# Later key/value pieces, the bank of the attended values, spaced transposes and copies on ScalarE, in an eight-core hybrid attention and convolution layer

## The chip, the cores and the metric

The kernel runs as one program on the 8 cores of one Trainium2 chip. Cores 0 to 3 are one die, cores 4 to 7 the other. The metric is the device time of the slowest core in microseconds (us), taken as the median of the runs. For the kernel before it is 655.01 us over 3 runs (653.58 to 655.18).

## The reference

One layer of a streaming encoder, for 512 prompt frames and for 64 new frames of a running stream with 1024 cached frames. Model width 2048, 8 heads of 128, convolution width 31:

```python
mod = einsum('bd,de->be', silu(c), w_ada) + b_ada            # 2048 x 6144
shift, scale, gate = split(mod, 3)
h = rmsnorm(x, norm_g) * (1 + scale) + shift
z = einsum('btd,de->bte', h, w_in)
q, k, v, f_logit, g_a, glu_in, g_b, m_a, m_b = split(z)
q, k = rmsnorm(q, q_g), rmsnorm(k, k_g)
attn = softmax(q @ k.T * scale + F_q - F_k, causal) @ v       # F: running sum of log forget gates
y_a = attn * silu(g_a)
u = glu_lin * sigmoid(glu_gate); cv = depthwise_causal(u, state, conv_w, conv_b)
y_b = silu(layernorm(cv)) * silu(g_b)
merged = sigmoid(m_a) * (y_a @ w_oa) + sigmoid(m_b) * (y_b @ w_ob)
y = x + gate * (merged @ w_out)
```

It returns y, and k, v, the log forget values and the last 30 convolution inputs of the new frames.

## The kernel before

**Split over the cores.** Seven cores take 74 prompt frames each as their own (the last of them in a window of 512 that ends there), the eighth the sample request. Every core computes the keys and values of its whole window of 512 and everything else for its own 74 rows (104 for the convolution input). So every core streams all weights from HBM.

**The stream.** `make_plan` (L95) writes out one list, `stream`, of pieces of weights, 512 KB each. A piece lands in one of 12 slots of `w_raw` (ring, L62) by a transfer that SP's queue issues when the piece 12 places earlier has been used (`wait_used`). ScalarE rounds it to `w_hi` (`hi`, L709), VectorE writes the remainder `w_lo` over it (`lo`, L901), and TensorE multiplies three products of the parts (`piece`, L1419). Matmuls take fp32r operands, so three of them make one precise product. The kinds of pieces are

- `ada` and `kv0`, index 0 to 79: the modulation and the first 7 key/value columns, not touched by the change;
- `chunk`: two rows of 128 by 512 columns of q, ga, gl, gg, gb, ma or mb, 6 matmuls of 512 columns (L1451). 8 of them make a chunk;
- `kv`: the keys or values of one head, half of the contraction, 24 matmuls (L1432). Two of them make one head's keys or values;
- `gate`: a row of the gate's modulation, which VectorE alone adds up (L914);
- `pa`, `pb` and `out`: the output projections, 6 matmuls each (L1468, L1481).

`mixed` (L113) puts the two halves of a head's keys or values and n gate pieces between the 8 pieces of a chunk (loop L129 to L132). The merge-gate chunks ma and mb follow without such company (L133). In this list the index of a piece is its place: q0 starts at 80, gl1 at 158, ma0 at 210, ma1 at 226, pa at 274, out at 306, the last is 337.

**Work beside the stream.** The plan also places stages at indices of the list, by an assumed time of 0.213 us for a matmul pass. `follows(us, n)` and `begins(us, n)` are the first index for which so much matmul time has passed. Each engine goes through the indices in order: it runs the stages at that index and then its share of the pieces 7 places ahead (`LEAD`), or 4 places ahead from ma0 on (`LEAD_M`). So a stage that waits holds up the splitting of the later pieces on its engine. For head t the stages are: squares of the keys (`k_square`, `k_square_low`), their sum by TensorE (`k_sum`, bank 7, `B_SS`), the root (`k_root`, ScalarE), `k_norm` and `k_join` (VectorE, `k_join` also waits for the transfer `past_k`), `scores` (TensorE, banks 4 to 6, `B_SC`), `score_max`, `exp` (ScalarE), the transpose of the values (`turn v`, TensorE into bank 3, `B_TURN`, read by `v_tok` on VectorE), `turn_probs` (TensorE), the copies into `p_t` (`probs_first` on ScalarE, `probs_second` on VectorE), `values` (TensorE, `B_AV`, which is bank 6), and `attend` (VectorE). `scores` waits for `attended, t` (L1361), since it writes the bank that `attend` reads. `keep_kv` (ScalarE) copies a finished key or value out of the one bank that all `kv` pieces use, so the next head's pieces wait for it (L1428); for values it also waits for `turn v` of the head whose buffer it takes. The other users of bank 3 are the transposes of q, u and gb; each turn waits until the one before it was read (L1306). GpSimd computes the convolution of half of the channels after each `conv_in` (L679, L685). After the last head come the layer norm of the convolution (`channel_tiles` to `conv_low`) and the transpose of the attended rows.

Of the kernel before, what the change touches and what calls it, by code (L numbers as in the profile page):

```python
# [34 lines left out]
H = 8  # L35
# [54 lines left out]
B_AV = B_SC + 2  # L90
# [4 lines left out]
def make_plan():  # L95
# [33 lines left out]
    for own, (h, v), n in ((("ga", 0), (3, 1), 4), (("gl", 0), (4, 0), 4), (("gg", 0), (4, 1), 4),  # L129
                           (("q", 1), (5, 0), 4), (("ga", 1), (5, 1), 4), (("gl", 1), (6, 0), 4),  # L130
                           (("gg", 1), (6, 1), 4), (("gb", 0), (7, 0), 4), (("gb", 1), (7, 1), 0)):
        stream += mixed(key_value(h, v), chunk(*own), n)  # L132
    stream += [u for c in range(KT // HC) for name in ("ma", "mb") for u in chunk(name, c)]  # L133
# [54 lines left out]
    for name, c in [u[1:3] for u in stream if u[0] == "chunk" and u[3] == 0]:  # L188
        n = where["chunk", name, c, PIECES - 1]
        if name == "q":  # L190
# [8 lines left out]
            at("dve", n + 1, "q_cols", c)  # L199
# [20 lines left out]
        if name in ("ma", "mb"):  # L220
            at("act", n + 1, "merge_gate", name, c)

    start, squares, b, d = first + 1, first + 1, bias, first
    kept = {}

# [8 lines left out]
    for t in range(H):  # L234
# [22 lines left out]
        n = max(begins(0, b), kept.get((t, 1), first), begins(5, d))  # L257
# [5 lines left out]
        at("act", n + 1, "probs_first", t)  # L263
        at("dve", n + 1, "probs_second", t)
# [5 lines left out]

    n = max(follows(3, d + 1), where["chunk", "ma", 0, 0])
# [3 lines left out]
    n = where["chunk", "ma", 1, 5]  # L275
# [56 lines left out]
CHUNKS = [u[1:3] for u in STREAM if u[0] == "chunk" and u[3] == 0]  # L332
TURNED = [s[1:] for n in range(STEPS) for s in PLAN["pe"].get(n, []) if s[0] == "turn"]
# [13 lines left out]
def build(nc, a, o):  # L347
    ctx = ExitStack()
    with ctx:
# [344 lines left out]
        def _(act):  # L694
# [65 lines left out]
            def stage(what, *arg):  # L760
# [17 lines left out]
                if what == "q_root":  # L778
# [6 lines left out]
                    act.activation(q_sum[:], q_sum[:], ACT.Exp, scale=-0.5).then_inc(q_rooted, 1)  # L785
                if what == "sigmoid":
# [59 lines left out]
                if what == "probs_first":  # L846
                    t, = arg
                    act.wait_ge(tr_done, t + 1)
                    if t:
                        act.wait_ge(av_done, t)  # L850
                    act.activation(p_t[:, 0:6].rearrange("p j q -> p (j q)"), ps[:, B_SC, 0:6 * OWN], ACT.Copy).then_inc(pt_ready, 1)
                if what == "attended_high":
# [19 lines left out]
                if what == "conv_high":  # L872
                    act.wait_ge(yb_ready, 1)
                    act.activation(yb_hi[:], cv[:], ACT.Copy).then_inc(yb_hi_ready, 1)
                if what == "merged_high":
# [12 lines left out]
        def _(dve):  # L888
# [116 lines left out]
            def stage(what, *arg):  # L1005
# [37 lines left out]
                if what == "q_cols":  # L1043

                    c, = arg
                    dve.wait_ge(turned, turn_done("q", c))
                    if c == 0:
                        dve.wait_ge(qgs_ready, 1)
                    dve.tensor_scalar(qn[:, HC * c:HC * (c + 1)].rearrange("p h q -> p (h q)"), ps[:, B_TURN, 0:HC * OWN], q_gs[:], None, ALU.mult).then_inc(qn_ready, 1)
                    dve.wait_ge(qn_ready, c + 1)  # L1050
                    dve.sem_inc(turn_read, 1)
# [15 lines left out]
                if what == "conv_in":  # L1067
# [8 lines left out]
                    dve.tensor_copy(tail[:, HC * c:HC * (c + 1)], ext[:, HC * c:HC * (c + 1), EXT - PADW:EXT]).then_inc(tail_ready, 1)  # L1076
# [43 lines left out]
                if what == "probs_second":  # L1120
# [5 lines left out]
                    dve.wait_ge(tr_done, t + 1)  # L1126
                    if t:
                        dve.wait_ge(av_done, t)
                    full = KEY_T - 7
# [479 lines left out]
```

## Time and profile before

| | |
|---|---|
| median of 3 runs | 655.01 us |
| the profiled execution's own time | 660.6 us |
| its slowest core, 5 | 658.9 us |
| its other cores | 648.2 to 654.4 us |
| HBM read | 190.62 MB a core |

An engine's busy time is the union of its instructions. "Idle before" is the time for which the engine had nothing to run just ahead of an instruction, and what ended it. TensorE is in order: an idle of its own while operands of the next piece stand ready is lost time, where nothing later waits for something else.

### The profile page before, as it was taken

The numbers are of one execution on the slowest core, as the hardware profiler recorded it, in microseconds if no ns is written. First come the engines' busy times: TensorE is split into PE (matmuls) and PEld (weight loads), VectorE is DVE, ScalarE is ACT, GpSimd is POOL, SyncE is SP. The second block draws the span as 40 slices with busy tenths as digits, with TensorE's granted clock in tenths as the row PEclk, the third lists the DMA queues.
The fourth block names the chain that finished last, engine by engine and source line by source line (L and its number), as shares of the span: only waits on it lengthen the run. The fifth ranks groups of instructions, "written<-read, shape, count | busy, mean of one in ns | idle before, by whom it ended". The sixth has DMA issues, their size and how long they took to land.

```text
span 658.9 us, 8482 instructions; the slowest of 8 cores (648.2 to 658.9 us)
## 1 busy us (share of the span) xinstructions
PE 601.9 (91%) x3138; PEld 400.2 (61%) x3138; DVE 471.9 (72%) x515; ACT 364.5 (55%) x443; POOL 172.2 (26%) x147
## 2 busy tenths in 40 slices
PE   5469999999999799889979999999989899799986
PEld 4136566667576577567747786776556556456553
DVE  3423343338477767778789877978889798998895
ACT  5323333338456645544654465665867986665663
POOL 2000000000000000089999202999980000200000
PEclk9659999999999899979979999999999999899999
DMA  8999999999799899969987898977998999999993
GB/s 239 307 333 310 328 328 320 332 322 314 236 285 305 254 277 272 314 205 263 282 301 218 281 338 255 321 263 232 310 315 281 334 340 312 340 332 309 338 332 112
DMA packets 56937, 192.53 MB, mean 292 GB/s; under 512 B 9966, under 2 KB 10350, under 8 KB 56383
## 3 DMA queue, kind: packets, MB, share of 16 engines
q1 hardware_dynamic: 56896, 191.99, 92.2%
q8 instruction: 25, 0.41, 0.3%
q14 instruction: 16, 0.13, 0.1%
HBM read 190.62 MB, written 1.34 MB: 291 GB/s over the span
## 4 chain that ended last, share of the span: by engine, by line
PE 45%; DMA 25%; POOL 12%; DVE 9%; ACT 4%; issue 3%; SPq 2%; POOLq 0%; ACTq 0%; DVEq 0%
DMA w_raw<-in_w 21%; PE ps L1451 14%; PE ps L1432 9%; POOL acc L685 6%; POOL taps L679 6%; PE ps L1276 6%; PE ps L1468 5%; DVE w_lo L901 5%; DMA x_t<-in_x 2%; ACT w_hi L709 2%; PE ps L1481 2%; PE ps L1372 2%; PE ps L1247 2%; DMA past_k<-in_past_k 1%; PE ps L1388 1%
## 5 line engine op out<-in xcount | busy, mean ns | idle before, releaser
L901 DVE TENSOR_TENSOR w_lo<-w_raw,w_hi 128x1024 fp32r<-128x1024 f32 (+1 forms) x242 | 317.3, 1341 | 102.0 <-ACT w_hi L709 100.9
L709 ACT ACTIVATE w_hi<-w_raw 128x1024 fp32r<-128x1024 f32 (+1 forms) x242 | 248.1, 1049 | 148.9 <-DMA w_raw<-in_w 100.9
L679 POOL TENSOR_TENSOR taps<-ext,conv_w 128x296 f32<-128x296 f32 x62 | 76.9, 1242 | 322.2 <-DVE ext L1073 317.7
L1451 PE MATMUL ps<-w_hi,h_hi 128*74 128x512 f32 (+1 forms) x288 | 115.4, 401 | 2.9 <-DVE w_lo L901 2.8
L1451 PE MATMUL ps<-w_lo,h_hi 128*74 128x512 f32 (+1 forms) x288 | 112.7, 391 | 0.0
L1451 PE MATMUL ps<-w_hi,h_lo 128*74 128x512 f32 (+1 forms) x288 | 112.6, 391 | 0.0
L685 POOL TENSOR_TENSOR acc<-taps,acc 128x296 f32<-128x296 f32 x58 | 85.0, 1465 | 0.0
L1432 PE MATMUL ps<-h_hi,w_hi 128*128 128x512 f32 x144 | 58.5, 407 | 3.6 <-ACT kv_raw L817 3.6
L1451 PEld LDWEIGHTS ps<-w_hi,h_hi 128*74 128x74 f32 (+1 forms) x288 | 42.7, 148 | 29.8 <-DVE w_lo L901 9.0
L1432 PE MATMUL ps<-h_lo,w_hi 128*128 128x512 f32 x144 | 57.6, 400 | 0.0
L1432 PE MATMUL ps<-h_hi,w_lo 128*128 128x512 f32 x144 | 57.3, 398 | 0.0
L1451 PEld LDWEIGHTS ps<-w_lo,h_hi 128*74 128x74 f32 (+1 forms) x288 | 42.7, 148 | 23.3
L1451 PEld LDWEIGHTS ps<-w_hi,h_lo 128*74 128x74 f32 (+1 forms) x288 | 42.8, 149 | 19.4
L1247 PE MATMUL ps<-w_raw,c_pad 128*32 128x256 f32 x512 | 40.2, 432 | 13.4 <-DMA w_raw<-in_w 12.1
L1276 PE MATMUL ps<-h_hi,w_hi 128*128 128x512 f32 x112 | 46.4, 415 | 0.0
L1276 PE MATMUL ps<-h_lo,w_hi 128*128 128x512 f32 x112 | 44.2, 395 | 0.0
L1276 PE MATMUL ps<-h_hi,w_lo 128*128 128x512 f32 x112 | 44.0, 393 | 0.0
L914 DVE SCALAR_TENSOR_TENSOR gate_acc<-w_raw,c_silu,gate_acc 128x1024 f32<-128x1024 f32 x30 | 41.9, 1396 | 0.0
L1247 PEld LDWEIGHTS ps<-w_raw,c_pad 128*32 128x32 f32 x512 | 13.9, 117 | 37.8 <-DMA w_raw<-in_w 25.2
L747 ACT ACTIVATE x_t<-x_t,shift_s,scale_c 128x448 f32<-128x448 f32 x16 | 12.1, 758 | 42.4 <-DVE scale_c L958 42.4
L1432 PEld LDWEIGHTS ps<-h_hi,w_hi 128*128 128x128 f32 x144 | 28.0, 194 | 10.1 <-issue 4.1
L1432 PEld LDWEIGHTS ps<-h_hi,w_lo 128*128 128x128 f32 x144 | 28.0, 195 | 6.1
(189 smaller groups left out, 734.5 us busy)
## 6 DMA issues: line engine op xcount, KB each, us to landing
w_raw<-in_w SPq DMA_DIRECT2D x322, 512.0 KB, 9.5
w_raw<-in_w_kv SPq DMA_DIRECT2D x16, 448.0 KB, 11.7
past_v<-in_past_v SPq DMA_DIRECT2D x8, 576.0 KB, 7.4
x_t<-in_x SPq DMA_DIRECT2D x4, 1024.0 KB, 11.3
past_k<-in_past_k SPq DMA_DIRECT2D x8, 512.0 KB, 8.8
x_own<-in_x_own SPq DMA_DIRECT2D x4, 128.0 KB
out_y<-y_out SPq DMA_DIRECT2D x4, 128.0 KB
ext<-in_state SPq DMA_DIRECT2D x1, 416.0 KB, 10.1
```

The source lines that it names most:

```text
L679: pool.tensor_tensor(taps[:, w % 2], ext[:, four, w:w + OWN], conv_w[:, four, w:w + 1].broadcast_to([P, HC, OWN]), ALU.mult).then_inc(conv ...
L685: pool.tensor_tensor(acc[:] if w < W else cv[:, four], taps[:, (w - 1) % 2], acc[:] if w > 1 else conv_w[:, four, W:W + 1].broadcast_to([P ...
L709: act.activation(w_hi[:, s % PARTS, 0:w], w_raw[:, n % RING, 0:w], ACT.Copy).then_inc(hi_ready, 1)
L901: dve.tensor_tensor(w_lo[:, n % RING, 0:w], w_raw[:, n % RING, 0:w], w_hi[:, s % PARTS, 0:w].bitcast(F32), ALU.subtract).then_inc(lo_ready, 1)
L914: ins = dve.scalar_tensor_tensor(out=dst, in0=w_raw[:, n % RING], scalar=c_silu[:, k:k + 1], in1=dst, op0=ALU.mult, op1=ALU.add)
L1247: mm = pe.matmul(ps[TC * j:TC * (j + 1), B_SS, 0:2 * P], c_pad[:, CK * q + kk], w_raw[:, n % RING, 2 * P * j:2 * P * (j + 1)], start=(q == ...
L1276: mm = pe.matmul(ps[:, j], w[:, P * j:P * (j + 1)], x[:, k], start=(k == 0 and m == 0), stop=(k == KT - 1 and m == 2))
L1372: mm = pe.matmul(ps[0:OWN, b, 0:n], qn[:, t], past_k[:, at - WIN:at - WIN + n] if at else kn[:], start=False, stop=True)
L1432: mm = pe.matmul(ps[:, B_KV], w[:, P * kk:P * (kk + 1)], x[:, k], start=(k == 0 and m == 0), stop=(k == KT - 1 and m == 2))
L1451: mm = pe.matmul(ps[0:WIN - first, chunk_bank(name, c)], x[:, k, first:WIN], w[:, CW * kk:CW * (kk + 1)], start=(k == 0 and m == 0), stop= ...
L1468: mm = pe.matmul(ps[0:OWN, 2 * (j % 2) + b], x[:, k], w[:, CW * kk:CW * (kk + 1)], start=(k == 0 and m == 0), stop=(k == H - 1 and m == 2))
L1481: mm = pe.matmul(ps[0:OWN, B_F + j % 2], x[:, k], w[:, CW * kk:CW * (kk + 1)], start=(k == 0 and m == 0), stop=(k == KT - 1 and m == 2))
```

## The change

- The keys/values of heads 6 and 7: (6,1) goes from chunk gg1 to gb0, (7,0) from gb0 to gb1, and (7,1) from gb1 to the pair ma0 and mb0. Chunks from gl1 on have 3 gate pieces instead of 4, 4, 4 and 0.
- `B_AV` is bank 7, that of the key sums, instead of bank 6. `scores` no longer waits for `attended`; `k_sum` waits for the `attend` of all `values` before it in the order, `values` for the read of all sums before it and for the previous `attend`. `k_sum` waits for the logarithm (`k_logged`) and no longer for the exponential behind it.
- The first value transpose is placed at index `first + 12` (92 instead of 102), and no `turn v` within 4.5 us of planned matmul time behind another turn.
- `q_cols`, the tail copy of `conv_in`, the two small copies into `p_t` and `gate_row` go from VectorE to ScalarE.
- Merge gates of ma1 and later follow the last `values`; the layer norm's start follows the last `attend` too.

```diff
-B_AV = B_SC + 2
+B_AV = B_SS
...
+    for own, keys, n in ((("ga", 0), (3, 1), 4), (("gl", 0), (4, 0), 4), (("gg", 0), (4, 1), 4),
+                         (("q", 1), (5, 0), 4), (("ga", 1), (5, 1), 4), (("gl", 1), (6, 0), 3),
+                         (("gg", 1), None, 3), (("gb", 0), (6, 1), 3), (("gb", 1), (7, 0), 3)):
+        stream += mixed(keys and key_value(*keys), chunk(*own), n)
+    stream += mixed(key_value(H - 1, 1), chunk("ma", 0) + chunk("mb", 0), 0)
+    stream += [u for c in range(1, KT // HC) for name in ("ma", "mb") for u in chunk(name, c)]
...
-            at("dve", n + 1, "q_cols", c)
+            at("act", n + 1, "q_cols", c)
...
             at("dve", n + 1, "conv_in", c)
+            at("act", n + 2, "conv_tail", c)
...
+    chunk_turns = sorted(n for n, said in stages["pe"].items() for s in said if s[0] == "turn")
...
-        n = max(begins(0, b), kept.get((t, 1), first), begins(5, d))
+        n = max(begins(0, b) if t else first + 12, kept.get((t, 1), first), begins(5, d))
+        for m in chunk_turns:
+            if m <= n < follows(4.5, m):
+                n = follows(4.5, m)
         pe(n, 0.5, "turn", "v", t)
...
-        at("act", n + 1, "probs_first", t)
-        at("dve", n + 1, "probs_second", t)
+        at("act", n + 1, "turned_probs", t)
+        at("dve", n + 1, "probs_inverse", t)
...
+    for name, c in [u[1:3] for u in stream if u[0] == "chunk" and u[3] == 0 and u[1] in ("ma", "mb")]:
+        at("act", max(where["chunk", name, c, PIECES - 1] + 1, d + 2 if c else 0), "merge_gate", name, c)
...
-    n = where["chunk", "ma", 1, 5]
+    n = max(where["chunk", "ma", 1, 5], follows(3, d + 1))
     at("dve", n, "channel_tiles", 0)
...
-        at("dve", n + 1, "gate_row", j)
+        at("act", n + 1, "gate_row", j)
...
+SUMMED = [s for n in range(STEPS) for s in PLAN["pe"].get(n, []) if s[0] in ("k_sum", "values")]
+VALUES_BEFORE_SUM = [len([s for s in SUMMED[:SUMMED.index(("k_sum", t))] if s[0] == "values"]) for t in range(H)]
+SUMS_BEFORE_VALUES = [len([s for s in SUMMED[:SUMMED.index(("values", t))] if s[0] == "k_sum"]) for t in range(H)]
...
-                if what == "probs_first":
+                if what == "turned_probs":
...
+                    act.activation(p_t[:, 6:6 + full].rearrange("p j q -> p (j q)"), ps[:, B_SC + 1, 0:full * OWN], ACT.Copy).then_inc(pt_ready, 1)
+                    act.activation(p_t[0:LAST_T, KEY_T - 1], ps[0:LAST_T, B_SC + 1, full * OWN:(full + 1) * OWN], ACT.Copy).then_inc(pt_ready, 1)
...
             def channel_sum():
+                pe.wait_ge(attended, H)
...
                 if what == "k_sum":
-                        pe.wait_ge(root_ready, t)
+                        pe.wait_ge(k_logged, t)
+                    if VALUES_BEFORE_SUM[t]:
+                        pe.wait_ge(attended, VALUES_BEFORE_SUM[t])
...
                 if what == "scores":
-                        pe.wait_ge(attended, t)
...
                 if what == "values":
+                    pe.wait_ge(k_logged, SUMS_BEFORE_VALUES[t])
+                    if t:
+                        pe.wait_ge(attended, t)
```

The waits of pa and pb for the merge gates are taken from the banks that these then use; the banks themselves come out of the same rotation, which now starts two chunks later.

## Rows read from the trace of the kernel before

**Rows 1.** The page of core 5: busy us, share of the span, instructions.

```profile
PE 601.9 (91%) x3138; PEld 400.2 (61%) x3138; DVE 471.9 (72%) x515; ACT 364.5 (55%) x443; POOL 172.2 (26%) x147
```

**Rows 2.** One of the cores: span and mean granted clock.

```profile
core 6: 654.4 us, clock 0.971
```

**Rows 3.** Busy time by stretch, core 5; the last three numbers: clock, DMA, GB/s.

```profile
165.00:476.00 311.00, 296.77 (x1442) 210.88 (x1434) 243.77 (x249) 174.70 (x209) 148.56 (x115) 0.97 0.90 274
...
476.00:549.00 73.00, 68.93 (x309) 41.83 (x309) 66.06 (x62) 57.28 (x69) 14.83 (x10) 1.00 0.97 320
549.00:649.00 100.00, 93.06 (x397) 55.46 (x396) 89.26 (x87) 66.04 (x66) 4.53 (x1) 0.98 0.98 322
...
615.00:630.00 15.00, 13.62 (x59) 7.87 (x56) 12.74 (x12) 10.61 (x11) 0.00 (x0) 1.00 1.00 343
```

**Rows 4.** TensorE's waits, core 5, 165 to 476 us: us, times, longest.

```profile
PE ps L1369 <- DVE y_a L1139: 5.6, 2, 4.6
PE ps L1320 <- DVEq L1075: 4.7, 2, 3.3
PE ps L1432 <- ACT kv_raw L817: 3.6, 1, 3.6
```

**Rows 5.** The same of core 6, 165 to 476 us.

```profile
PE ps L1369 <- DVE y_a L1139: 3.0, 2, 2.5
PE ps L1432 <- ACT kv_raw L817: 2.5, 1, 2.5
```

**Rows 6.** Busy time in stretches at a granted clock of 0.50: three of core 5, two of core 6.

```profile
219.80:223.20 3.40, 3.40 (x8) 2.71 (x9) 2.60 (x3) 3.40 (x4) 0.00 (x0) 0.50 0.97 270
281.30:288.00 6.70, 5.47 (x15) 4.51 (x16) 5.06 (x7) 4.88 (x6) 5.34 (x7) 0.50 0.89 276
339.30:346.00 6.70, 4.62 (x9) 1.94 (x10) 4.26 (x5) 2.33 (x2) 6.47 (x5) 0.50 0.77 275
...
220.80:224.10 3.30, 3.02 (x7) 2.47 (x8) 2.46 (x3) 2.74 (x4) 0.00 (x0) 0.50 0.95 281
282.20:285.50 3.30, 3.13 (x10) 2.65 (x11) 1.09 (x3) 2.77 (x4) 3.08 (x5) 0.50 0.92 317
```

**Rows 7.** Timeline of VectorE, core 5, around the longest wait: start, us, instruction.

```profile
320.66 0.78 DVE L1105 TENSOR_TENSOR kn<-kn,past_k 128x448 f32<-128x448 f32 x1 [4.14 <-DMA past_k<-in_past_k]
...
331.78 5.21 DVE L901 TENSOR_TENSOR w_lo<-w_raw,w_hi 128x1024 fp32r<-128x1024 f32 x3
...
340.90 0.33 DVE L1139 SCALAR_TENSOR_TENSOR y_a<-ps,stat_inv,y_a 74x128 f32<-74x128 f32 x1
```

**Rows 8.** VectorE's splitting with GpSimd at work (285 to 366 us), then without (366 to 405).

```profile
L901 DVE TENSOR_TENSOR w_lo<-w_raw,w_hi 128x1024 fp32r<-128x1024 f32 x25 | 40.8, 1656 | 3.7 <-ACT w_hi L709 3.6
...
L901 DVE TENSOR_TENSOR w_lo<-w_raw,w_hi 128x1024 fp32r<-128x1024 f32 x14 | 17.2, 1233 | 4.7 <-ACT w_hi L709 4.7
```

**Rows 9.** Groups by shape: busy us, mean ns.

```profile
L1320 PE MATMUL ps<-ident,kv_raw 128*128 128x128 f32 x32 | 5.4, 294 | 4.7 <-DVEq L1075 4.7
...
L1379 PE MATMUL ps<-ident,probs 74*128 74x74 f32 x64 | 5.4, 227 | 0.0
...
L1130 DVE COPY p_t<-ps 128x148 f32<-128x148 f32 x8 | 2.3, 288 | 0.6 <-PE ps L1379 0.6
...
L807 ACT ACTIVATE gb_t<-ps 128x296 f32<-128x296 f32 x2 | 0.8, 418 | 4.7 <-PE ps L1325 4.7
```

**Rows 10.** Timeline of ScalarE, core 5: start, us, instruction.

```profile
205.05 1.28 ACT L700 ACT_TABLE_LOAD   x1
206.34 0.60 ACT L793 ACTIVATE z_sig<-ps 74x512 f32<-74x512 f32 x1
...
219.04 0.58 ACT L817 ACTIVATE kv_raw<-ps 128x512 f32<-128x512 f32 x1
```

**Rows 11.** TensorE's waits, core 5, 476 to 549 us.

```profile
PE ps L1451 <- DVE w_lo L901: 2.7, 7, 1.3
PE ps L1329 <- DVE ch_sum L1149: 1.4, 1, 1.4
```

More of the change, by code:

```diff
@@ L128, in make_plan @@
     later_keys = HEADS0 + 1
[L129 to L133, printed above, removed]
+    for own, keys, n in ((("ga", 0), (3, 1), 4), (("gl", 0), (4, 0), 4), (("gg", 0), (4, 1), 4),
[4 more added lines that the diff above has]
+    stream += [u for c in range(1, KT // HC) for name in ("ma", "mb") for u in chunk(name, c)]
     stream += [(name, j, r) for j in range(KT // HC) for name in ("pa", "pb") for r in range(H // CK)]
@@ L785, in stage @@
                     act.activation(q_sum[:], q_sum[:], ACT.Exp, scale=-0.5).then_inc(q_rooted, 1)
+                if what == "q_cols":
+                    c, = arg
+                    act.wait_ge(turned, turn_done("q", c))
+                    act.wait_ge(qgs_ready, 1)
+                    act.activation(qn[:, HC * c:HC * (c + 1)].rearrange("p h q -> p (h q)"), ps[:, B_TURN, 0:HC * OWN], ACT.Identity, scale=q_gs[:]).then_inc(qn_ready, 1)
+                    act.wait_ge(qn_ready, c + 1)
+                    act.sem_inc(turn_read, 1)
+                if what == "conv_tail":
+                    c, = arg
+                    act.wait_ge(u_ready, c + 1)
+                    act.activation(tail[:, HC * c:HC * (c + 1)], ext[:, HC * c:HC * (c + 1), EXT - PADW:EXT], ACT.Copy).then_inc(tail_ready, 1)
                 if what == "sigmoid":
@@ L850, in stage @@
                         act.wait_ge(av_done, t)
+                    full = KEY_T - 7
                     act.activation(p_t[:, 0:6].rearrange("p j q -> p (j q)"), ps[:, B_SC, 0:6 * OWN], ACT.Copy).then_inc(pt_ready, 1)
+                    act.activation(p_t[:, 6:6 + full].rearrange("p j q -> p (j q)"), ps[:, B_SC + 1, 0:full * OWN], ACT.Copy).then_inc(pt_ready, 1)
+                    act.activation(p_t[0:LAST_T, KEY_T - 1], ps[0:LAST_T, B_SC + 1, full * OWN:(full + 1) * OWN], ACT.Copy).then_inc(pt_ready, 1)
                 if what == "attended_high":
@@ L874, in stage @@
                     act.activation(yb_hi[:], cv[:], ACT.Copy).then_inc(yb_hi_ready, 1)
+                if what == "gate_row":
+                    c, = arg
+                    act.wait_ge(gate_summed, c + 1)
+                    act.activation(gate_row[:, CW * c:CW * (c + 1)], ps[0:OWN, B_F + c % 2], ACT.Copy).then_inc(gate_ready, 1)
                 if what == "merged_high":
@@ L1042, in stage @@
                     dve.sem_inc(chunk_read, 1)
[L1043 to L1051, printed above, removed]
                 if what == "attn_gate":
@@ L1075, in stage @@
                     dve.sem_inc(turn_read, 1)
-                    dve.tensor_copy(tail[:, HC * c:HC * (c + 1)], ext[:, HC * c:HC * (c + 1), EXT - PADW:EXT]).then_inc(tail_ready, 1)
                 if what == "conv_gate":
@@ L1119, in stage @@
                                       ALU.add).then_inc(turn_read, 1)
-                if what == "probs_second":
+                if what == "probs_inverse":
                     t, = arg
@@ L1164, in stage @@
                     dve.tensor_tensor(yb_lo[:], cv[:], yb_hi[:].bitcast(F32), ALU.subtract).then_inc(yb_lo_ready, 1)
-                if what == "gate_row":
-                    c, = arg
-                    dve.wait_ge(gate_summed, c + 1)
-                    dve.tensor_copy(gate_row[:, CW * c:CW * (c + 1)], ps[0:OWN, B_F + c % 2]).then_inc(gate_ready, 1)
                 if what == "merge":
@@ L1457, in piece @@
                     if r == 0:
+                        if j < 2:
+                            pe.wait_ge(m_ready, max([i - GATED + 1 for i, c in enumerate(CHUNKS) if i >= GATED and chunk_bank(*c) == 2 * j + b], default=1))
                         if j == 0:
-                            pe.wait_ge(m_ready, 2 * KT // HC - 2 + b)
                             pe.wait_ge(yb_lo_ready if b else ya_lo_ready, 1)
-                        if j == 1:
-                            pe.wait_ge(m_ready, 2 * KT // HC)
                         if j >= 2:
```

8 lines of the change are left out of this document (removed).

## The prediction

> **What bounds the kernel now.** I read the page's busy times first, then busy time by stretch, then TensorE's waits, then the granted clock. TensorE is busy for 91% of the span, VectorE for 72%, ScalarE for 55% [rows 1]. By stretch there are two kernels in one. From 165 to 476 us (index 80 to 225, where keys, values and heads run beside the stream) TensorE is busy for 296.8 of 311 us, and the DMA moves 274 GB/s, while it reaches 343 in its best 15 us [rows 3]. So here TensorE sets the pace and the DMA has slack: 311 x 274 = 85.2 MB would take 248 us at 343, 63 us less. From 476 us on the DMA moves 320 and 322 GB/s at a share of 0.97 and 0.98 [rows 3]. 73 x 320 + 100 x 322 = 55.6 MB, which at 343 need 162 us of the 173: 11 us of slack, and TensorE's own busy time is 162 too. This part is bounded by both almost equally. Its 309 matmuls in 68.93 us are 0.223 us each [rows 3]: 1.34 us for a chunk piece, 5.4 for a `kv` piece. I use these below.
>
> In the first part all that TensorE loses are three kinds of wait: 5.6 us at the scores for `attend`, 4.7 us at value transposes for a reader of bank 3 (3.3 and 1.4), 3.6 us at a `kv` piece for `keep_kv` [rows 4]. After the long ones the clock stands at 0.50, that is 1.2 instead of 2.4 GHz, for 3.4, 6.7 and 6.7 us [rows 6]. A busy matmul engine at half clock loses half of its busy time: (3.40 + 5.47 + 4.62) / 2 = 6.7 us. Core 5 so loses 13.9 + 6.7 = 20.6 us. Core 6 waits 3.0 + 2.5 [rows 5], and I take the transposes' 4.7 us of core 5 for it too: 10.2 us, with (3.02 + 3.13) / 2 = 3.1 us of half clock [rows 6], 13.3 in all. Since the DMA has 63 us of slack in this part, I expect a microsecond saved there to move all that follows.
>
> **The change, part by part, on the profiled execution.**
>
> *Attended values in bank 7.* The scores of head t no longer wait for `attend` of head t-1. In the trace the longest such wait comes from VectorE's queue: `k_join` waits 4.14 us for the transfer of past keys, everything behind it is late, and `attend` runs at 340.90, just before the scores [rows 7]. In the new plan `attend` is awaited by the next `k_sum` behind a `values`. In the old plan values 1 and 2 stand at 129 and 143, the sums 4 and 5 at 138 and 152: seven pieces and more between, 9 us, against a longest wait of 4.6. Working the new plan gives values 4 at 170 and sum 6 at 182, values 6 at 207 and sum 7 at 216. The wait is covered, saving 5.6 us (core 6: 3.0) and the third half-clock stretch, 2.3. If the cover failed, the same 4.6 would be paid at `k_sum`. What comes next on TensorE are two gl1 pieces and a `kv` piece, whose three splits end at 337.0 [rows 7]; the scores would end near 340, as the wait began at 341.38 - 4.59 = 336.8, with some 3 us of scores.
>
> *First value transpose ten indices earlier.* `keep_kv` of the values of head 3 waits for this transpose and, on ScalarE, stands behind `exp` of head 0, which waits for the scores. It ends at 219.6 [rows 10]. In the new plan it is at 102, ahead of that `exp`, right behind the piece that it copies, which lies four chunk pieces and the first scores ahead of the waiting one. Saved: 3.6 us (2.5) and 1.7 us of half clock (1.5). Late next is `exp` 0, just ahead of it at 219, wanted by `turn_probs` behind the next `kv` piece, 5.4 us further: covered.
>
> *Turns spaced.* `turn v` 2 stood one index behind `turn u` 0 and waited 3.3 us for `conv_in`. It goes behind the next `kv` piece (index 136), over 6 us later, so this wait goes, with the second half-clock stretch, 2.7 us (1.6). `turn_probs` of that head stays at 137. `turn v` 6 against `turn u` 1 (1.4 us) is parted too (196 and 187), but `turn gb` 0 falls at 199, only two chunk pieces (2.7 us) behind `turn v` 6, and the spacing looks only at turns ahead of it. There was 1.4 us of wait with one piece, 1.3 us, between, so anything from 0 to 3.3 us can be due; I take 1.4, cancelling the other. A saving of 3.3 remains.
>
> *Key/value pieces later.* No matmul and no byte goes; the last three heads' pieces only move. Gate pieces come to 5 x 4 + 4 x 3 = 32, as before. Up to index 226 the same pieces are multiplied. What moves past 226 by the hand-worked plan is the transpose of head 7's values and `turn_probs` 7: 4 x 0.27 and 9 x 0.23 = 3.1 us [rows 9]. Scores 7 come at 225, values 7 at 239 (before: 215 and 229). These 3.1 us return in the second part, where TensorE has no slack to speak of: 0. Moved past them on SP's queue are only `store_k`, `store_v`, `past_k` and `past_v` of heads 6 and 7, each issued well before its reader. Chunk gg1, now without keys, is DMA-heavy: 8 + 3 pieces and a head's past rows, some 6.9 MB, 20 us at 343, against TensorE's 10.7 us of chunk and what a head adds. The 12 slots cover that difference. Price between 0 and 3; I take 0.
>
> *Second convolution half and layer norm.* `turn u` 1 comes about one `kv` piece earlier, the layer norm's first sum eleven pieces later (242 for 231). So the 1.4 us wait for `ch_sum` [rows 11] goes. The chain ends at 266 by the plan, pb, its reader, is at 278: 12 pieces, 16 us of cover.
>
> *Copies on ScalarE.* VectorE gives up 8 x 0.29 for the first small copy [rows 9] and about as much again for the second, the two `q_cols`, two tail copies and four `gate_row`: some 9 us of 472. ScalarE takes 8 x (0.3 + 0.25), 2 x 0.42 for `q_cols`, which has the shape of `gb_t` [rows 9], and about 3 us for the rest, 8 us in all; it is 55% busy [rows 1]. Relief counts where GpSimd slows VectorE: there a split takes 1.66 us instead of 1.23 [rows 8]. I give it nothing in the sum: TensorE did not wait for `w_lo` in the first part.
>
> The Trainium skill speaks against these copies. Its page "ScalarE: Activation LUTs" (section "What ACT_TABLE_LOAD costs") prices an ACTIVATE with immediate operands at 186 ns + 0.833 ns a column, 309 ns for the 148 columns of the first small copy against VectorE's 288 [rows 9]. It would make the copies no cheaper in total, only moved; as they are hidden, the sum stays.
>
> *Table loads and the lead of four.* The plan now alternates k_root 7, merge gates, exp 7, `ln_root` and `ln_silu` more often: by hand I count 13 loads from index 165 on, where there were 10. Three at 1.28 us [rows 10] are 3.8 us of ScalarE, where from ma0 on it is only 4 pieces, 5.4 us, ahead. TensorE waited 2.7 us for `w_lo` there [rows 11]. Between 0 (the DMA is as slow) and 3.8 us, I take 1.3, one more wait like the longest. The same section of "ScalarE: Activation LUTs" puts a switch at 2.66 us with its drain, so 8.0 us for three; the trace shows the next ACTIVATE 0.01 us behind a load of 1.28 [rows 10], so by the rows the drain isn't paid here.
>
> **Sum.** Core 5: 13.9 - 1.4 (the wait that comes back) + 6.7 + 1.4 (`ch_sum`) - 1.3 = 19.3, 658.9 to 639.6. Core 6: 10.2 - 1.4 + 3.1 + 1.4 - 1.3 = 12.0, 654.4 to 642.4 [rows 2]. So the slowest core would be near 642.4, and the profiled execution's own time, 1.7 above its span, 644.1 instead of 660.6. That execution lay 5.6 above the median because core 5 was unlucky with the wait for `attend`. A median run's slowest core, 655.0 - 1.7 = 653.3, is like core 6: 655.0 - 12.0 = **643.0 us**. Its own range is 638 (all of core 5's loss is typical, and the relief of VectorE counts) to 648.
>
> **The rivals.**
>
> *Waits move to VectorE (0.26).* With TensorE faster, the next thing ready too late is `w_lo`. For it: VectorE is busy for 243.8 of 311 us, its splits cost a third more beside GpSimd [rows 3, 8], and it idles 4.1 us for `past_k` [rows 7]. If the saved time is spent waiting for `w_lo` at two or three of these places, 7 of the 12 us come back: 650. Against it: no such wait is among rows 4.
>
> *Slower: splitting with a lead of four can't serve the last head (0.08).* The place is index 208 to 257. Here head 7's whole chain, the merge gates and the layer norm now share ScalarE's and VectorE's queues, with four pieces of cover. If TensorE gets each of 50 pieces only at the pace of splitting beside GpSimd, 1.66 [rows 8] instead of 1.34, that is +16 us against a gain of 12: 659. It decides once more than 0.24 us a piece is lost. Against it: GpSimd should be done by about index 230, and two `kv` pieces of 5.4 us give the splitting time.
>
> *The DMA takes it back (0.08).* If the second part runs at its 173 us whatever happens, and the first part's higher pace costs latency, so that the ring runs dry there as well, only a trifle is left: 654. Against it: 63 us of slack in the first part. The skill's "DMA: Bandwidth & Descriptors" (section "Specifications") gives about 358 GB/s of HBM for a core; by that figure the 55.6 MB need 155 us instead of 162, still more slack.
>
> **Chances.** Forecast 0.58, waits moved 0.26, slower 0.08, DMA 0.08. Within 0.3% (2 us), which is what a measurement of this kernel can tell from none, falls most of the DMA case and a little of the second: 0.08. Faster: 0.58 + 0.25 + 0.01 = 0.84. Slower: 0.08. The range that leaves out the slower case, most of the DMA case and the far tails is 636 to 651.
>
> **What would show it.** Right: TensorE's waits between 165 and 470 us hold neither `attend` nor `keep_kv` nor the long transpose wait; the granted clock stays at 1.00 from 165 to the first long wait behind 549; TensorE begins index 226 some 12 us earlier on a core like 6. Wrong: waits for `w_lo` of more than 3 us in the first part (rival one), a pace above 1.6 us a piece between 208 and 257 (rival two), or a second part longer by what the first has gained.

## The result: 650.6 us, four instead of twelve microseconds gained

The changed kernel takes 650.57 us (median of 4 runs, 649.83 to 650.80), the kernel before beside it 655.1 us (653.58 to 661.18, 4 runs). The ratio is 0.9937, with an interval from 0.9917 to 0.9956: faster, by 4.5 us, where I had forecast 12. In some executions the cores of one die run at a lower granted clock and the whole takes some per cent longer; the ratios here leave these out, the medians do not. The page is that of core 2, with the columns of [rows 1]:

```profile
span 648.9 us, 8482 instructions; the slowest of 8 cores (639.8 to 648.9 us)
...
PE 597.7 (92%) x3138; PEld 400.6 (62%) x3138; DVE 468.5 (72%) x491; ACT 372.0 (57%) x470; POOL 177.5 (27%) x147
```

Spans of two cores, which answer to [rows 2] (there core 6 has 654.4 us at 0.971):

```profile
core 5: 641.4 us, clock 0.973
core 6: 646.0 us, clock 0.967
```

Core 5 is 17.5 us faster than in the profiled execution before, close to my 19.3; core 6 is 8.4 us faster, not 12. That core 5 was 4.5 us slower than core 6 before and is 4.6 us faster now says how little a single core's span proves. TensorE's waits in the first part, core 5 and then core 6, answer to [rows 4, 5]:

```profile
PE ps L1463 <- DVEq L1084: 8.1, 1, 8.1
PE ps L1463 <- DVE w_lo L928: 0.9, 1, 0.9
PE ps L1360 <- DVE sq_lo L1109: 0.5, 1, 0.5
PE ps L1332 <- DVE v_tok L1135: 0.3, 1, 0.3
...
PE ps L1463 <- DVEq L1084: 8.9, 1, 8.9
PE ps L1332 <- DVE v_tok L1135: 3.0, 1, 3.0
```

The three waits that I wanted gone are gone: no y_a, no kv_raw at a key/value piece, no 3.3 us at a transpose of values. (L1332 is the transpose of gb0, which I had let wait between 0 and 3.3 us.) In their place stands one wait that the kernel before did not have, 8.1 to 9.0 us on all eight cores, for L1084. On the page it is the idle time in front of the chunks' matmuls, and a dip in the slices of section 2 (in tenths; PE, PEclk and DMA):

```profile
L1463 PE MATMUL ps<-w_hi,h_hi 128*74 128x512 f32 (+1 forms) x288 | 116.3, 404 | 12.2 <-DVEq L1084 9.0
...
PE   6469999999999999999999499899999989899987
PEclk9769999999999999999999889899999999999989
DMA  8999999999799999999999957898889999999992
```

L1084 is the `dve.sem_inc(chunk_read, 2)` at the end of `glu`. Chunks take banks 0 and 1 in turn, so gb0, the ninth, goes into the bank that still holds gl1. Its first piece may start when `glu` has read gl1, and `glu` needs the sigmoid of gg1, the chunk that has just ended. Before the change the second piece of (6,1) and the values of head 5, more than 5 us of matmuls, stood between the end of gg1 and gb0. The change takes away both: the piece goes to index 194 and the values of head 5 to 187, and only the small sum of head 6 (`k_sum`, L1360 and L1361) is left between the chunks. The three timelines of core 0 show why the wait is 8 us and not the 3 of a bare sigmoid and `glu`. First TensorE (start, duration, instruction, idle time before it in brackets):

```profile
363.22 0.39 PE L1361 MATMUL ps<-sq_lo,ones_r 128*128 128x512 f32 x1
371.79 0.68 PE L1463 MATMUL ps<-w_hi,h_hi 128*74 128x512 f32 x1 [8.19 <-DVEq L1084]
```

ScalarE meanwhile:

```profile
359.36 1.06 ACT L718 ACTIVATE w_hi<-w_raw 128x1024 fp32r<-128x1024 f32 x1
364.53 1.06 ACT L718 ACTIVATE w_hi<-w_raw 128x1024 fp32r<-128x1024 f32 x1 [4.11 <-DMA w_raw<-in_w]
366.25 1.06 ACT L718 ACTIVATE w_hi<-w_raw 128x1024 fp32r<-128x1024 f32 x1 [0.66 <-DMA w_raw<-in_w]
367.84 1.06 ACT L718 ACTIVATE w_hi<-w_raw 128x1024 fp32r<-128x1024 f32 x1 [0.53 <-DMA w_raw<-in_w]
368.91 1.28 ACT L709 ACT_TABLE_LOAD   x1
370.21 0.60 ACT L813 ACTIVATE z_sig<-ps 104x512 f32<-104x512 f32 x1
```

and VectorE:

```profile
362.23 2.87 DVE L928 TENSOR_TENSOR w_lo<-w_raw,w_hi 128x1024 fp32r<-128x1024 f32 x2
365.02 1.84 DVE L941 SCALAR_TENSOR_TENSOR gate_acc<-w_raw,c_silu,gate_acc 128x1024 f32<-128x1024 f32 x1
366.79 4.09 DVE L928 TENSOR_TENSOR w_lo<-w_raw,w_hi 128x1024 fp32r<-128x1024 f32 x3
370.84 0.75 DVE L1081 SCALAR_TENSOR_TENSOR nat<-ps,valid_u,z_sig 104x512 f32<-104x512 f32 x1
```

TensorE ends its work at 363.6. The sigmoid stands in ScalarE's queue behind three roundings of later pieces, and these wait for their transfers: 4.11 us, most of it before TensorE stopped, then 0.66 and 0.53. The third ends at 368.9, 5.3 us after TensorE stopped, 2.1 of it waiting and 3.2 rounding; then come 1.3 us for the table, 0.6 for the sigmoid and 0.75 for `glu`, and the rest is signalling. VectorE wouldn't have been much earlier: it splits the same late pieces up to 370.9, in front of `glu`. The granted clock falls during the wait and is still at 0.50 when TensorE starts again. Two stretches of core 0, the columns of [rows 3] and [rows 6]:

```profile
360.00:367.00 7.00, 3.60 (x16) 2.37 (x14) 7.00 (x7) 2.23 (x3) 6.78 (x5) 1.00 1.01 345
367.00:377.30 10.30, 5.51 (x20) 3.69 (x21) 7.08 (x7) 8.34 (x12) 0.53 (x1) 0.50 0.83 271
```

Of the half-clock stretch TensorE works 5.51 us, of which half is lost: 2.8 us. So the wait costs core 0 8.2 + 2.8 = 11.0 us. In the first stretch the DMA moved 345 GB/s, next to the 343 that [rows 3] have for their best, so the transfers could hardly have come sooner.

By TensorE's timeline, from the first chunk matmul of one index to the first of the next, in us, for core 0 and in the mean of the eight cores:

```
                        80->158   158->226   226->end of 337
before, core 0           159.9      142.4        175.0
changed, core 0          152.6      147.3        175.9
before, mean of eight    160.6      139.1        177.3
changed, mean of eight   152.3      146.0        174.0
```

The forecast gain came up to index 158 (8.4 us in the mean), was due to grow up to 226 and was overrun there by this wait. Core 0 of the kernel before was one of its two slowest from 158 to 226 (a wait of 3.9 us for y_a, then 6.8 us at half clock), so it shows the loss there too small, 4.9 us where the mean has 6.9. It also hides that the part behind 226 became 3.3 us shorter.

**The theories.** Theory 1: the lost gain is the bank. gb0 waits for `glu` because no key/value piece stands between gg1 and gb0; ScalarE's queue, held by transfers, makes it long, and half the clock makes it longer. Theory 2: a chunk without key/value pieces outruns the DMA wherever it stands, and L1084 is only where it shows. Theory 3: VectorE is the bound and the waits move about.

### The profile page after: what moved, and what is told of

Same layout as the page of the kernel before. It is cut to its first block, busy times and chain, and to the rows that moved or that the text cites. A ratio compares the mean times of both kernels' runs of the same rounds, so it can differ in the third digit from the quotient of the medians.

```text
span 648.9 us, 8482 instructions; the slowest of 8 cores (639.8 to 648.9 us)
## 1 busy us (share of the span) xinstructions
PE 597.7 (92%) x3138; PEld 400.6 (62%) x3138; DVE 468.5 (72%) x491; ACT 372.0 (57%) x470; POOL 177.5 (27%) x147
## 4 chain that ended last, share of the span: by engine, by line
PE 59%; DMA 23%; DVE 8%; ACT 4%; issue 3%; SPq 2%; ACTq 0%; DVEq 0%
PE ps L1463 22%; DMA w_raw<-in_w 18%; PE ps L1444 12%; PE ps L1283 5%; DVE w_lo L928 5%; PE ps L1492 5%; PE ps L1479 4%; DMA past_k<-in_past_k 3%; DMA x_t<-in_x 2%; PE ps L1400 2%; ACT w_hi L718 2%; PE ps L1381 2%; SPq L571 2%; PE ps L1254 1%; PE ps L1305 1%
## 5 line engine op out<-in xcount | busy, mean ns | idle before, releaser
L688 POOL TENSOR_TENSOR taps<-ext,conv_w 128x296 f32<-128x296 f32 x62 | 79.2, 1278 | 293.2 <-DVE ext L1091 288.7
L694 POOL TENSOR_TENSOR acc<-taps,acc 128x296 f32<-128x296 f32 x58 | 87.1, 1502 | 0.0
L1444 PE MATMUL ps<-h_hi,w_hi 128*128 128x512 f32 x144 | 57.3, 398 | 0.0
L1254 PE MATMUL ps<-w_raw,c_pad 128*32 128x256 f32 x512 | 38.9, 426 | 13.2 <-DMA w_raw<-in_w 12.1
L1283 PE MATMUL ps<-h_hi,w_hi 128*128 128x512 f32 x112 | 46.3, 413 | 0.0
L941 DVE SCALAR_TENSOR_TENSOR gate_acc<-w_raw,c_silu,gate_acc 128x1024 f32<-128x1024 f32 x30 | 45.8, 1527 | 0.0
## 6 DMA issues: line engine op xcount, KB each, us to landing
x_t<-in_x SPq DMA_DIRECT2D x4, 1024.0 KB, 10.9
```

Source lines behind the costliest of these rows:

```text
L688: pool.tensor_tensor(taps[:, w % 2], ext[:, four, w:w + OWN], conv_w[:, four, w:w + 1].broadcast_to([P, HC, OWN]), ALU.mult).then_inc(conv ...
L694: pool.tensor_tensor(acc[:] if w < W else cv[:, four], taps[:, (w - 1) % 2], acc[:] if w > 1 else conv_w[:, four, W:W + 1].broadcast_to([P ...
L941: ins = dve.scalar_tensor_tensor(out=dst, in0=w_raw[:, n % RING], scalar=c_silu[:, k:k + 1], in1=dst, op0=ALU.mult, op1=ALU.add)
L1254: mm = pe.matmul(ps[TC * j:TC * (j + 1), B_SS, 0:2 * P], c_pad[:, CK * q + kk], w_raw[:, n % RING, 2 * P * j:2 * P * (j + 1)], start=(q == ...
L1283: mm = pe.matmul(ps[:, j], w[:, P * j:P * (j + 1)], x[:, k], start=(k == 0 and m == 0), stop=(k == KT - 1 and m == 2))
L1444: mm = pe.matmul(ps[:, B_KV], w[:, P * kk:P * (kk + 1)], x[:, k], start=(k == 0 and m == 0), stop=(k == KT - 1 and m == 2))
```

## The experiments

Times are to be compared as ratios to the kernel before on the same chip: that kernel took 656.0 us on the chip of runs 1 to 3 and 651.4 to 651.9 on the others.

**1. The keys one chunk earlier.** The empty place moves from gg1 to gb0.

```
-  (("gg", 1), None, 3),   (("gb", 0), (6, 1), 3), (("gb", 1), (7, 0), 3)
+  (("gg", 1), (6, 1), 3), (("gb", 0), None, 3),   (("gb", 1), (7, 0), 3)
```

> Edit: the last two heads' pieces are shifted again, so that chunk gg1 has the pieces (6,1) beside it and chunk gb0 has none. Theory 1 (the lost gain is the bank: gb0's first piece must wait until `glu` 1 has read chunk gl1 in the same bank, and without a 5.6 us key/value piece between gg1 and gb0 that takes 8.2 us, with 7 to 10 us of half clock behind it): the wait for L1084's `chunk_read` is gone, the granted clock stays at 1.00 there, the time falls by 8.2 + 3.4 to 5 us, less what the DMA needs later: 641, between 638 and 645. Theory 2 (a chunk without key/value pieces outruns the DMA wherever it stands): the same 8 us come back as waits for `w_lo` or a transfer inside gb0 or at gb1, time 648 to 651. Theory 3 (VectorE is the bound): as theory 2, but the waits are for splits of VectorE spread over the first part, 647 to 651.

Measured: 641.99 us (641.85 to 643.12), ratio 0.9795 [0.9769, 0.9821]. The two stretches of core 0 shown above are now:

```profile
360.00:367.00 7.00, 7.00 (x39) 5.69 (x38) 6.97 (x9) 4.50 (x7) 6.24 (x4) 1.00 0.97 311
367.00:377.30 10.30, 10.30 (x53) 8.32 (x52) 10.15 (x12) 7.21 (x10) 0.00 (x0) 1.00 0.87 272
```

TensorE is busy throughout at full clock, while the DMA moves 311 and 272 GB/s. Core 0 takes 136.3 us from index 158 to 226 instead of 147.3: 11.0 less. That this is the very sum worked out above is chance: the eight cores gain from 5.4 to 11.0 us here, 8.3 in the mean, and core 0 is one of two without half clock in this part. Theory 1 holds. A chunk without keys is still there and brings no 8 us: gb1, the chunk behind it, goes into the bank of gg1, which was read a whole chunk earlier. The longest waits of TensorE in core 0's first part are

```profile
PE ps L1332 <- DVE nat L1098: 2.5, 1, 2.5
PE ps L1360 <- DVE sq_lo L1109: 1.7, 1, 1.7
PE ps L1463 <- DVE w_lo L928: 0.7, 2, 0.4
```

The 8 us that theories 2 and 3 wanted back as waits for w_lo are not there. The first line is `turn gb` 0, which now stands close behind its product (run 8 takes it up).

**2. The old order of the stream, all the rest of the change kept.**

```
-  gl1: (6,0) 3   gg1: none 3     gb0: (6,1) 3   gb1: (7,0) 3   ma0, mb0: (7,1)
+  gl1: (6,0) 4   gg1: (6,1) 4    gb0: (7,0) 4   gb1: (7,1) 0   ma0, mb0: none
```

> Edit: order of the weight stream as in the kernel before (all key/value pieces beside gl1, gg1, gb0, gb1, none at ma0/mb0), every other part of the change kept. Theory 1: the bank wait is gone as in the run above; the other parts keep their gain of 7.5 us at index 158, so 643, between 640 and 648; what the moved pieces are worth by themselves is the difference to the changed kernel, about -7. Theory 2 (moving pieces is harmless by itself, the gain is lost to the DMA): within 2 us of the changed kernel, 649 to 652. Theory 3: within 2 us of the changed kernel too.

Measured: 641.97 us (641.71 to 643.49), ratio 0.9796 [0.9769, 0.9823]. So the later keys, which the change brings beside three other things, make the kernel slower by 1.4% of 655, some 9 us: without them it gains 2.0%, some 13 us, about the 12 that I had forecast for the whole. Theories 2 and 3, which wanted 649 to 652, fall. One wait is left that the changed kernel has not, behind index 226, the same on all eight cores:

```profile
PE ps L1336 <- DVE ch_sum L1159: 3.9, 1, 3.9
```

The layer norm's first sum here comes at index 234, not 244, and the sum over the convolved channels isn't ready. It is worth its own run (7). With this wait in it, the old stream shows the price of the moved pieces too small.

**3. No gate pieces beside gg1.** Gate pieces 3, 3, 3, 3 over gl1, gg1, gb0, gb1 become 4, 0, 4, 4. Nothing stands between gg1 and gb0 here either, but three transfers fewer are due during gg1 (1.6 MB at 512 KB each, where my expectation says 3.1).

> Edit: the gate pieces are spread 4, 0, 4, 4 over chunks gl1, gg1, gb0, gb1, where the change has 3, 3, 3, 3. The bank that gb0 needs is released as before, by `glu` 1, and no key/value piece stands between. What changes is the DMA's work during gg1: three pieces fewer, 3.1 MB less. Theory 1 with ScalarE's queue as the amplifier (the sigmoid of gg1 stands behind roundings that wait for their transfers): the wait for L1084 shrinks from 8.2 to the bare chain of table load, sigmoid and `glu`, 3 to 5 us, with little half clock: 645, between 642 and 648. If the wait is the bare chain already and the DMA has no part in it: 8 us stay, 650. Theory 2: the wait shrinks to nothing since the DMA keeps up.

Measured: 645.96 us (644.73 to 647.58), ratio 0.9846 [0.9814, 0.9877]. In core 0 the wait is 5.8 us instead of 8.2:

```profile
PE ps L1463 <- DVEq L1084: 5.8, 1, 5.8
```

on the eight cores it is 5.2 to 6.0 instead of 8.1 to 9.0. ScalarE's queue shows where the rest went. TensorE stops at 363.7 here, and only one rounding is still to be done, which ends 2.9 us later; in the changed kernel there were three, and the last ended 5.3 us after the stop:

```profile
362.56 1.06 ACT L718 ACTIVATE w_hi<-w_raw 128x1024 fp32r<-128x1024 f32 x1 [1.16 <-DMA w_raw<-in_w]
365.56 1.06 ACT L718 ACTIVATE w_hi<-w_raw 128x1024 fp32r<-128x1024 f32 x1 [1.94 <-DMA w_raw<-in_w]
366.63 1.28 ACT L709 ACT_TABLE_LOAD   x1
367.93 0.60 ACT L813 ACTIVATE z_sig<-ps 104x512 f32<-104x512 f32 x1
```

The transfers lengthen the wait, and don't make it: with fewer of them it shrinks by 2.4 us, and a part stays. The 5.8 us lie just above my bound of 5, and theory 2's zero is ruled out. The "little half clock" did not come: 6.8 us at 0.50 follow on six cores, 3.4 on two. And the ratio lies 0.9%, some 6 us, below the changed kernel's, more than the wait and its half clock give back: from index 158 to 226 the eight cores need 3.2 us less in the mean. What the rest is no run shows; the two ratios were not taken side by side.

The next three runs start from run 1 and put one other part of the change back.

**4. The attended values back in the scores' bank.**

```
-B_AV = B_SS
+B_AV = B_SC + 2          # and the scores wait for attend(t - 1) again
```

> Edit, on the run with the keys at gg1 (642.0): the attended values go back into the bank that the next scores need, and the scores wait for `attend` again. Theory A (my term for the bank was right: this wait cost 3.9 and 5.6 us in cores 0 and 5 of the kernel before, with up to 2.3 us of half clock): 3 to 6 us slower, 646, between 644 and 649, with waits for y_a at the scores. Theory B (the wait came only from VectorE being late with the copies and the old turns, which are gone): the scores hardly wait, 642 to 643.

Measured: 646.75 us (645.4 to 652.0, 10 runs) against 651.77 before, ratio 0.9931 [0.9906, 0.9956], 1.3% or 8.5 us above run 1. Core 2, the slowest:

```profile
PE ps L1377 <- DVE y_a L1150: 7.5, 5, 2.9
```

Theory A, and more than its 3 to 6 us: five heads wait, not two as in [rows 4] (three to five on the eight cores), and behind two of the waits the granted clock of core 2 is 0.50 for 3.4 us each. That VectorE's shorter queue would hide the wait (theory B) is refuted. Why more heads wait here than in the kernel before no run tells.

**5. The copies back on VectorE.** Turned probabilities, `q_cols`, tails and `gate_row`:

```
-        at("act", n + 1, "turned_probs", t)
-        at("dve", n + 1, "probs_inverse", t)
+        at("act", n + 1, "probs_first", t)
+        at("dve", n + 1, "probs_second", t)
...
-            at("act", n + 1, "q_cols", c)
+            at("dve", n + 1, "q_cols", c)
...
-        at("act", n + 1, "gate_row", j)
+        at("dve", n + 1, "gate_row", j)
```

> Edit, on the run with the keys at gg1 (642.0): the copies of turned probabilities, queries, tail and gate rows go back to VectorE as in the kernel before; stream, bank and turns stay. Theory A (as I counted, these 9 us of VectorE lie beside TensorE's work): no difference, 642, between 640.5 and 643.5. Theory B (VectorE's relief pays, since splits of weights stand behind the copies): 3 to 5 us slower, 645 to 647, with more waits for w_lo.

Measured: 639.9 us (637.43 to 640.4) against 651.77, ratio 0.9810 [0.9786, 0.9834], where run 1 has 0.9795. No difference that can be told, as theory A said. The page of this run beside run 1's (473.9 and 370.9 us) shows what was moved:

```profile
PE 594.7 (94%) x3138; PEld 400.2 (63%) x3138; DVE 479.6 (75%) x515; ACT 365.7 (58%) x444; POOL 189.0 (30%) x147
```

VectorE gets 5.7 us, ScalarE gives up 5.2, and TensorE is busy for 594.7 us instead of 595.8.

**6. The turns back:** no spacing, and the first transpose of values without its lead of ten pieces.

```
-        n = max(begins(0, b) if t else first + 12, kept.get((t, 1), first), begins(5, d))
-        for m in chunk_turns:
-            if m <= n < follows(4.5, m):
-                n = follows(4.5, m)
+        n = max(begins(0, b), kept.get((t, 1), first), begins(5, d))
```

> Edit, on the run with the keys at gg1 (642.0): no spacing of the turns and no ten pieces lead for the first transpose of values; stream, bank and copies stay. Theory A (my terms): the `keep_kv` wait of 2.1 to 3.6 us and the transposes' waits of 4.7 us come back, with some 3 us of half clock: 8 to 10 us slower, 651, between 648 and 653, so this is the largest part of the gain. Theory B (the waits overlap with what another engine needs anyway): 2 to 4 us slower, 645.

Measured: 645.70 us (643.71 to 646.73) against 651.77, ratio 0.9903 [0.9877, 0.9928]: 1.0 to 1.1% or 7 us above run 1, between the two theories and nearer to mine. Core 0:

```profile
PE ps L1324 <- DVEq L1090: 4.0, 2, 3.3
PE ps L1329 <- DVE nat L1095: 2.8, 1, 2.8
PE ps L1441 <- ACT kv_raw L834: 0.8, 1, 0.8
```

The turns' 3.3 us is there to the digit on all eight cores, with 6.8 us of half clock behind it here and on core 5, 3.4 on four cores and none on two. But the wait for kv_raw is 0.8 us, not the 2.1 of this core before: that wait is shortened by something else in the change, which this run keeps.

**7. The old stream with the layer norm later.** On run 2:

```
-    n = max(where["chunk", "ma", 1, 5], follows(3, d + 1))
+    n = max(where["chunk", "ma", 2, 0], follows(3, d + 1))
```

> Edit, on the run with the old stream (642.0, where TensorE waits 3.9 us for `ch_sum`): the layer norm's first sum starts at the first piece of ma2, as it comes about in the changed kernel, ten pieces later. Theory A (the old stream is as good as the new one, and the wait for `ch_sum` is a loss of its own): the wait goes and the time falls by 3 to 4 us, 638.5, between 637 and 640.5. Theory B (the second part is bound by the DMA, which is ahead only by what TensorE waits): the wait goes but comes back as waits for w_lo, 641 to 642.

The four times lay from 634.3 to 669.1 us and gave no ratio, so it went a second time, with the changed kernel and run 1 on one chip (all unaltered), and with a fourth kernel in which the copies are back on VectorE as in run 5.

> The old stream with the later layer norm again, whose four times lay apart (634.3 to 669.1) so that nothing could be said of it. Theory A: 0.973 to 0.977 of the kernel before, 3 to 4 us below the keys at gg1. Theory B (the layer norm's place moves nothing): as the keys at gg1, 0.979 to 0.981.

> The changed kernel itself, unaltered, beside the next three on one chip, so that they can be compared with it directly. All theories: 0.992 to 0.995 of the kernel before, as measured (0.9937).

> The keys at gg1 again, unaltered: the same text as the first such run, now beside the changed kernel itself. Theory 1 (bank wait and its half clock): 0.978 to 0.981 of the kernel before, 8 to 10 us below the changed kernel of the same call.

> The previous one with the copies (turned probabilities, queries, tail, gate rows) back on VectorE. Theory A (the copies are worth nothing on either engine, as the first such run says: 0.981 against 0.9795): within 0.3% of the previous one. Theory B (ScalarE, with its table loads, is what the later part waits for, and the copies cost there): 1 to 3 us faster than the previous one. Theory C (VectorE's relief pays once TensorE waits for nothing else): 2 to 4 us slower.

```
kernel                               median us   ratio   interval
before                                 651.40
changed                                647.59    0.9947  0.9928 to 0.9967
keys at gg1 (run 1)                    638.21    0.9800  0.9776 to 0.9823
old stream, layer norm later (run 7)   636.67    0.9762  0.9737 to 0.9787
the same, copies on VectorE            635.32    0.9752  0.9731 to 0.9773
```

Run 1 lies 9.4 us below the changed kernel on the same chip. Run 7's ratio of 0.9762 is the one that theory A gave, but it lies only 1.5 us below run 1 and not 3 to 4, and the intervals overlap a little. Run 2 has 0.9796: the ratios put the layer norm's place at 2 us or so, with an uncertainty as large, less than the 3.9 us of wait that it removes. Beside the changed kernel, whose layer norm starts equally late (index 244, here 245), run 7 is 10.9 us faster on the same chip: this is the cleaner price of the moved pieces. With the copies back on VectorE the time is 1.35 us lower, which theory A (within 0.3%) and theory B (1 to 3 us) both allow; as run 5 moved the other way, by 0.0015 of the ratio, I count them as worth nothing that these runs can tell. In run 7 core 0 keeps of all the waits of the first part

```profile
PE ps L1462 <- DVE w_lo L927: 0.9, 3, 0.5
```

and its 158 to 226 takes 132.8 us, as on every other core, where the kernel before needed 136.5 to 142.4.

**8. The transposes of gb0 and gb1 later,** on run 1. The plan's `follows(4, n)` ahead of `turn gb` becomes `follows(8, n)`, which puts gb0's behind the next key piece, at 201.

> Edit, on the run with the keys at gg1 (0.980 of the kernel before): the transposes of gb0 and gb1 come eight instead of four microseconds behind their products, so that gb0's stands behind the next key piece. There TensorE waits 2.5 us (3.3 on a core) and then runs 3.4 us at half clock. Theory A: both go, 2.5 + 1.7 = 4 us, 0.974 to 0.976 of the kernel before, level with the best version. Theory B (the second part is bound by the DMA and takes it back): 0.979 to 0.981.

Measured: 636.48 us (634.38 to 639.73) against 651.9, ratio 0.9758 [0.9734, 0.9782], as theory A had it. The wait for `nat` is gone from core 0's list of the first part, which now reads

```profile
PE ps L1463 <- DVE w_lo L928: 1.9, 3, 1.2
PE ps L1360 <- DVE sq_lo L1109: 1.0, 1, 1.0
```

So the change with its empty chunk at gb0 and this one number altered is level with the best version of the old stream: both are about 15 us below the kernel before and 11 below the changed one.

## Why the prediction was wrong, step by step

*What bounds the kernel: right.* TensorE set the pace up to 476 us, and what it no longer waited for moved all that follows.

*Attended values in bank 7: right.* No wait for y_a is left in the changed kernel, and none appears at `k_sum` for `attended`. The size is another matter. Put back, the wait costs 8.5 us on the improved kernel (run 4); I had 5.6 + 2.3 on core 5, but on core 6, on which the 643.0 rests, only 3.0. The two are not quite the same thing, since more heads wait in run 4 than in the kernel before.

*First value transpose and spaced turns: right in place, somewhat high in size.* I had 3.6 + 1.7 and 3.3 + 2.7 on core 5, for core 6 8.9 us in all; run 6 measures 7.

*`turn gb` 0 behind `turn v` 6: right.* I let 1.4 us come back, between 0 and 3.3; the wait is 1.8 us in core 0, 3.0 in core 6 and 0.3 in core 5, at L1332 for `v_tok`. Cores 0, 2 and 6 run at half clock for 3.4 us behind it, which I had not priced. In run 1 the same transpose waits for another reason (`nat`), and run 8 shows that more can be had there than I thought.

*Key/value pieces later: here it failed.* I priced it at 0, between 0 and 3, and wrote that in gg1 the "12 slots cover that difference". I had asked of this chunk whether the DMA brings its bytes, and not which bank the next chunk writes and who has to have read it. The move costs 9 us (run 2, ratio 0.9796 against 0.9937), or 11 with the layer norm equally late (run 7); in core 0 the wait is 8.2 us, and half clock takes 2.8 more. My own rows had part of the means for it: [rows 10] show a table load and a sigmoid of 1.28 and 0.60 us in a chunk's reader, and a `kv` piece of 5.4 us covers such a chain. The DMA did have a part (2.4 of the 8.2 us go when three gate pieces go, run 3), through ScalarE's queue and not by pieces that TensorE wanted too late. The instructions queued ahead of the sigmoid are named nowhere in my working, and they are most of the wait, 5.3 of the 8.2 us.

*What is moved past index 226: right to neglect, wrong in size.* I took a transpose of [rows 9] at its 227 or 294 ns. Instructions of one group overlap. The changed kernel's core 0:

```profile
471.10 0.60 PE L1327 MATMUL ps<-ident,kv_raw 128*128 128x128 f32 x4
471.46 0.48 PE L1463 MATMUL ps<-w_hi,h_hi 128*74 128x512 f32 x1
...
478.39 0.74 PE L1388 MATMUL ps<-ident,probs 74*128 74x74 f32 x9
478.94 0.43 PE L1463 MATMUL ps<-w_hi,h_hi 128*74 128x512 f32 x1
```

Four of the one take 0.36 us up to the next matmul, nine of the other 0.55: 0.9 us, not 3.1.

*Layer norm later: right in direction, too small.* There is no wait for `ch_sum` in the changed kernel's second part; in the old stream of run 2 there is one of 3.9 us, as against 1.4 in [rows 11]. But from index 226 to 258 every core needs 48.1 us instead of 53.4, where I had 1.4 us of gain. The waits for w_lo there are gone too; which part of the change did that no run shows.

*Copies on ScalarE: right.* No effect that can be told, twice (run 5 and the pair around run 7). The 9 us were rather 6. ScalarE's line in core 0 of the changed kernel, to be read beside VectorE's 288 ns in [rows 9]:

```profile
L873 ACT ACTIVATE p_t<-ps 128x148 f32<-128x148 f32 x8 | 2.3, 285 | 0.0
```

So the work only moved, as I took it. The Trainium skill ("ScalarE: Activation LUTs", section "What ACT_TABLE_LOAD costs") prices an ACTIVATE with immediate operands of this width at 309 ns; here it took 285.

*Table loads: right in number, no cost seen where I priced it.* From index 165 on there are 13 loads instead of 10, as counted, and the three more all come behind 226. The waits for w_lo from 476 to 549 us, before 2.7 us in seven, are 2.4 in two, so I see nothing of my 1.3 us. A load does cost where I had not looked: the one at 368.91 is 1.28 of the 8.2 us. The Trainium skill's price for a switch in the same section, 2.66 us with the drain, is not seen: in ScalarE's timeline above the load of 1.28 us ends at 370.19, and the sigmoid starts at 370.21.

*The rivals.* "Waits move to VectorE" gave 650 and the time is 650.6, but its mechanism is not what happened: w_lo costs core 5 0.9 us in the first part, and run 5 shows 5.7 us more of VectorE's work to be without effect. (The kernel before had such waits too, 0.2 us in core 5 and up to 0.8 in others, though my rows left them out.) The slower case fell: between index 208 and 258 TensorE waits for w_lo at most 1.1 us on any core. From 208 to 258 it takes 1.7 us a place in core 0, above my sign of 1.6, but that sign was badly drawn, since two `kv` pieces of 5.4 us are among the places; the 48 chunk pieces alone have 1.55 with all the small stages. The DMA case fell too: the part behind 226 became shorter. In the stretch from 360 to 367 us the cores read from 315 to 353 GB/s, below the about 358 GB/s that the Trainium skill ("DMA: Bandwidth & Descriptors", section "Specifications") gives for a core's share of HBM.

The step that failed is this one term, priced at 0 and measured at 9 to 11 us. Put in, 9 us on 643.0, it gives 652 against the measured 650.6. That they meet so well is partly luck: on core 6, from which the sum was made, the bank's 3.0 us was too small (8.5 in run 4), as was the layer norm's 1.4, and the turns' 8.9 too large (7 in run 6). What runs 4 and 6 put back, 15.5 us together, is what run 7 gains in all (2.4% of 651.4), against the 11.9 that I had for these two on core 6.

## What to carry to other kernels

Before work is taken out from between two pieces that share a buffer, name for the second piece who has to release its buffer, what that reader waits for, and what stands in the reader's queue ahead of it; the removed work was the cover of that whole chain, whatever it was meant for. An in-order engine that prepares pieces ahead of time puts the urgent instruction behind the unhurried ones, and if these wait for transfers, the urgent one waits for them too. When a change has several parts, look for the one that pays for nothing: here the parts around the moved pieces gain 13 us, and the pieces give 9 of them back.

## What the runs showed of the hardware

The price of a wait on TensorE is more than its length, and not the same on every core: in core 0, with a wait of 8.2 us, the granted clock fell to 0.50 (1.2 instead of 2.4 GHz) during the wait and stayed there for 10.2 us, for 5.5 of which TensorE was at work; in core 1, with 8.5 us, it stayed for 6.8. In run 1 the wait of 2.5 us for `nat` was followed by half clock in core 2 (3.4 us, clock 0.50), and by none in core 0, with the same code and the same length of wait. (Five other cores had it too, core 3 had none.) Core 2:

```profile
407.70:411.10 3.40, 3.15 (x17) 3.18 (x18) 3.25 (x3) 2.11 (x3) 3.32 (x4) 0.50 1.00 312
```

And a group's mean duration isn't its price on TensorE: nine transposes of 228 ns in the median take the queue 0.55 us, 61 ns each.
